# Gate and up biases of all experts loaded ahead, and their products over 32 rows with a repeated identity column

## The chip, the core and the metric

The kernel runs on one core of a Trainium2 chip. The core has a matrix engine (TensorE, PE in the profile, with a row PEld for its weight loads), three engines for elementwise work (VectorE, DVE; ScalarE, ACT; GpSimd, POOL), a SyncE (SP) that here issues all transfers, and 16 DMA engines that move the bytes from the chip's memory (HBM) to the on-chip buffer (SBUF). The metric is device time in microseconds (us), the median of several runs.

## The reference, cut to what matters

One layer of a hybrid block: a norm and one wide projection, two sequence mixers (a gated delta net and an RWKV-7 branch), a merge and an output projection, and then a mixture of experts (MoE) on 256 tokens, 32 experts, four of them for each token. The change lies in the MoE alone:

```python
def expert_block(args):
    xblk, e = args
    gu = xblk @ w_gu[e] + b_gu[e]                  # [tokens, 2048]: gate and up columns interleaved
    return _clamped_swiglu(gu) @ w_down[e] + b_down[e]

def _clamped_swiglu(gu):
    glu, lin = gu[..., ::2], gu[..., 1::2]
    glu = jnp.minimum(glu, SWIGLU_LIMIT)
    lin = jnp.clip(lin, -SWIGLU_LIMIT, SWIGLU_LIMIT)
    return glu * jax.nn.sigmoid(SWIGLU_ALPHA * glu) * (lin + 1.0)
```

All numbers are float32. `b_gu` is the gate and up bias, 32 experts by 2048 columns; `w_gu[e]` is 1024 by 2048 (8 MB), `w_down[e]` 1024 by 1024 (4 MB). So the experts' weights alone are 403 MB, and each is read once.

## The kernel before, in words

The program is written by hand, engine by engine, with semaphores between them. What stands first in an engine's code runs first; no scheduler changes the order. The mixers, the projections and the router take the first third of the time. After them the MoE runs over 16 **pairs** of experts.

**The weights.** SP loads each pair's weights in 12 **tiles** of 128 partitions by 16 KB (2 MB): 0 to 3 are gate and up weights of the pair's first expert, 4 to 7 those of the second, 8 and 9 the first expert's down weights, 10 and 11 the second's. Eight slots of SBUF hold them in turn (`weights`, L367 to L378). SP waits on `tiles_used`, which TensorE raises as it finishes with a tile, and then issues the load into the slot that came free. All loads of SP go through one hardware queue that the 16 DMA engines serve in the order of issue. The first four tiles are issued before the MoE begins, the next four once an earlier stage has let go of their slots.

**The gate and up biases.** `biases` (L380 to L387) is called after tile 3 and after tile 7 of each pair. For the first expert it loads the bias as two transfers of one partition by 4 KB, into partitions 64 and 96 of the constants' tile `cst`; for the second as one transfer of four partitions by 2 KB, into partitions 0, 32, 64 and 96 of `arena`.

**TensorE, for a pair.** `gates_of(q, ...)` (L980 to L1006) multiplies the up to 64 tokens of expert q with tiles 4q to 4q+3 (L994). Each product has a 64-column weight and 512 output columns, and the outputs go to partitions 0 to 63 and 64 to 127 in turn, so that two run side by side. Then four more products of the same shape add the bias (L1005): a row of ones, 1 partition by 64, times the bias row, 1 partition by 512. Expert 0's rows lie in two different groups of 32 partitions, expert 1's in four. Beside this TensorE gathers the next pair's tokens (`gather`, L976), transposes the activations (L1012), multiplies them with the down weights (`down_of`, L1025) and scatters the pair before into the sums (L968).

**VectorE, for a pair.** It copies the scatter matrix (L1839), takes the next pair's positions (L1840), makes the next selection matrices (`choose`, L1785 and L1786), and then, when the last bias product of an expert has signalled `brow_used`, clamps and multiplies (`activation`, L1816 to L1822).

Before the loop `gated_bias` (L962) adds the down biases of all tokens at once: their 32 rows, one for each expert, lie in partitions 0 to 31 of `cst`, loaded once (`bdn`, semaphore `moe_rows_in`). Two memsets of VectorE (L1801, L1802) and its copies of the first tokens (L1811) stand just ahead of the loop.

Of the kernel before, what the change touches and what calls it, by code (L numbers as in the profile page):

```python
# [20 lines left out]
ALU = mybir.AluOpType  # L21
# [3 lines left out]
P = 128  # L25
# [91 lines left out]
def hybrid_block(nc, A, slots=SLOTS):  # L117
    ctx = ExitStack()
    with ctx:
# [141 lines left out]
        brow0 = [cst[a:a + 1, K_M4 + P:K_M4 + P + 1024] for a in (64, 96)]  # L261
        brow1 = R[8][0:P:32, 512:1024]

        def bias_row(q, n):

            at = 32 * n if q else (64, 96)[n // 2]
            row = R[8][at:at + 1, 512:1024] if q else brow0[n // 2][:, 512 * (n % 2):512 * (n % 2 + 1)]
            return cst[at:at + 1, K_ONE:K_ONE + 64], row

# [52 lines left out]
        def _(sp):  # L322
# [57 lines left out]
            def biases(pair, e, q):  # L380

                sp.wait_ge(S("brow_used"), 2 * pair + q + 1)
                if q:
                    load(brow1, b_gu[bass.ds(e + 1, 1), :].rearrange("e (n f) -> (e n) f", n=4), "brow_in1")
                else:
                    for n in range(2):
                        load(brow0[n], b_gu[bass.ds(e, 1), 1024 * n:1024 * (n + 1)], "brow_in0")  # L387

# [17 lines left out]
            load(bdn, A["b_down"].rearrange("l e c -> (l e) c"), "moe_rows_in")  # L406
            load(nfb, A["norm_final"].rearrange("(a d) -> a d", a=1).partition_broadcast(P).rearrange("p a d -> p (a d)"), "moe_rows_in")
            for n in range(4):
                weights(0, 0, 0, n)
            biases(0, 0, 0)  # L410
            sp.wait_ge(S("pj_ready"), 12)

            def rest(pair, e, pp, n0=0):

                for n in range(n0, 12):
                    weights(pair, e, pp, n)
                    if n in (3, 7):
                        biases(pair, e, n // 4)
# [21 lines left out]
        def _(pe):  # L440
# [3 lines left out]
            for name, v in (("tiles_used", 8), ("brow_used", 2)):  # L444
                pe.sem_inc(S(name), v)
# [533 lines left out]
            def gates_of(q, pair, quad, pp):  # L979
# [18 lines left out]
                if q:  # L998
                    pe.wait_ge(S("brow_in1"), 16 * pair + 16)
                else:  # L1000
                    pe.wait_ge(S("brow_in0"), 32 * pair + 32)
                for n in (0, 2, 1, 3):
                    s = slice(64 * (n // 2), 64 * (n // 2) + 64)
                    one, row = bias_row(q, n)
                    ins = mm(ps[s, 4 + n % 2, :], one, row, start=False, stop=True, skip_group_check=True)  # L1005
                ins.then_inc(S("brow_used"), 1)  # L1006
# [46 lines left out]
            pe.wait_ge(S("moe_rows_in"), 32)  # L1053
# [341 lines left out]
        def _(dve):  # L1395
            V_ = nc.vector
            V = nc.vector
# [402 lines left out]

            V.memset(PgT[:, 1, :, :].rearrange("p c t -> p (c t)"), 0.0)  # L1801
# [11 lines left out]
            def activation(q, pair):  # L1813

                dve.wait_ge(S("brow_used"), 2 * pair + q + 3)
# [20 lines left out]
            def pair_of_experts(pair, e, pp):  # L1836

                dve.wait_ge(S("pt_ready"), pair + 1)
                V.tensor_copy(PgT[:, pp, :, :].rearrange("p c t -> p (c t)"), ps[:, 7, 0:T]).then_inc(S("pt_copied"), 1)  # L1839
                V.tensor_copy(cur, tab[:, bass.ds(e + 2, 2), :]).then_inc(S("cur_ready"), 1)  # L1840
                dve.wait_ge(S("cur_ready"), pair + 1)
                choose()

                activation(0, pair)
                take_tokens(2 * pair + 2, 1 - pp, 0)
                act_columns(0, pair)
                activation(1, pair)
                take_tokens(2 * pair + 3, 1 - pp, 1)
                act_columns(1, pair)
                take_output(0, pair, pp)  # L1850
                take_output(1, pair, pp)
# [18 lines left out]
            dve.wait_ge(S("moe_rows_in"), 32)  # L1870
# [88 lines left out]
```

## Time and profile before

| | |
|---|---|
| time, three runs | 1485.68 us median (1485.22 to 1487.2) |
| the profiled execution | 1486.95 us, its span 1485.2 us |
| busy share of the span | PE 95%, PEld 55%, DVE 34%, ACT 20%, POOL 12% |
| granted TensorE clock, mean | 0.995 of full speed |
| moved by DMA | 461.86 MB, 311 GB/s over the span |
| DMA from 594 us to 1448 us (slices 17 to 39 of 40) | 427 to 428 GB/s |

The MoE loop begins near 551 us of the span and ends near 1474 us. TensorE's busy share includes time in which its products overlap, and its waits for weights are short and many, so the 95% alone does not say whether TensorE or the transfers set the pace. That is read from the waits, from the rate of the transfers and from the rows further down.

### The profile page before, as it was taken

What the parts mean: (1) busy time and instruction counts of PE and PEld (TensorE: products, weight loads), DVE (VectorE), ACT (ScalarE), POOL (GpSimd) and SP (SyncE); (2) the same over time, 40 slices, a digit from 0 to 9 for tenths busy, and PEclk for the clock granted to TensorE, in tenths of its full rate; (3) what the DMA queues carried; (4) which work ended last, traced back from release to release, by engine and by line L of the source; (5) the groups of instructions that cost most, each with busy time, mean ns of one, the idle gap of its engine ahead of it and who ended that gap; (6) DMA issues with size and microseconds to landing.
All of it is one profiled execution on the core that took longest, in us unless ns stands there. A gap on an engine that the chain in (4) does not pass through costs nothing.

```text
span 1485.2 us, 22950 instructions
## 1 busy us (share of the span) xinstructions
PE 1413.5 (95%) x9884; PEld 818.1 (55%) x9884; DVE 505.6 (34%) x954; ACT 301.9 (20%) x483; POOL 181.4 (12%) x60
## 2 busy tenths in 40 slices
PE   9999999999999999999999999898898998998987
PEld 8999889998987973333333333333333333333332
DVE  3783227483805642222222222211222222112223
ACT  5676455341304111001001001000010010000101
POOL 5676531001005500000000000000000000000000
PEclk9999999999999999999999999999999999999999
DMA  7645430211028389999999999999999999999994
GB/s 242 185 157 156 129 114 3 86 31 53 8 83 286 112 364 402 427 427 428 427 427 427 428 428 427 427 428 427 428 427 428 427 428 427 428 428 427 427 427 198
DMA packets 78384, 461.86 MB, mean 311 GB/s; under 512 B 5489, under 2 KB 47985, under 8 KB 53618
## 3 DMA queue, kind: packets, MB, share of 16 engines
q1 hardware_dynamic: 78322, 460.95, 76.2%
q8 instruction: 49, 0.80, 0.2%
q14 instruction: 13, 0.11, 0.0%
HBM read 459.88 MB, written 1.05 MB: 310 GB/s over the span
## 4 chain that ended last, share of the span: by engine, by line
PE 66%; DMA 26%; DVE 5%; issue 1%; ACT 1%; SPq 0%; DVEq 0%
PE ps L994 22%; DMA ring<-in_w_gate_up 14%; DMA arena<-in_w_gate_up 12%; PE ps L673 5%; PE ps L1025 5%; PE ps L485 4%; PE ps L486 4%; PE ps L487 4%; PE ps L1005 2%; PE ps L612 2%; PE ps L620 2%; PE ps L968 2%; DVE arena L1822 1%; PE ps L1012 1%; PE ps L976 1%
## 5 line engine op out<-in xcount | busy, mean ns | idle before, releaser
L1379 ACT ACTIVATE arena<-arena 128x512 f32<-128x512 f32 x32 | 20.2, 630 | 849.3 <-DVE arena L1816 849.3
L994 PE MATMUL ps<-ring,arena 128*64 128x512 f32 x768 | 174.8, 601 | 16.2 <-DMA ring<-in_w_gate_up 16.2
L994 PE MATMUL ps<-scr,arena 128*64 128x512 f32 x768 | 171.1, 595 | 15.2 <-DMA scr<-in_w_gate_up 15.2
L1816 DVE TENSOR_SCALAR arena<-ps 128x512 f32<-128x512 f32 x32 | 22.1, 692 | 443.5 <-PE ps L1005 443.5
L485 PE MATMUL ps<-scr_r 128*128 128x256 f32 x448 | 129.8, 290 | 2.0 <-DVE scr_r L1419 2.0
L1892 POOL TENSOR_TENSOR ring_r<-ring,scr_r 128x2048 fp32r<-128x2048 f32 x26 | 120.1, 4623 | 66.2 <-ACT scr_r L1101 66.1
L486 PE MATMUL ps<-scr_r 128*128 128x256 f32 x448 | 126.7, 283 | 0.0
L487 PE MATMUL ps<-scr_r,ring_r 128*128 128x256 f32 x448 | 126.6, 283 | 0.0
L994 PE MATMUL ps<-arena 128*64 128x512 f32 x512 | 113.9, 594 | 12.5 <-DMA arena<-in_w_gate_up 12.5
L994 PEld LDWEIGHTS ps<-ring,arena 128*64 128x64 f32 x768 | 53.5, 138 | 128.9 <-issue 100.4
L994 PEld LDWEIGHTS ps<-scr,arena 128*64 128x64 f32 x768 | 54.6, 137 | 124.8 <-issue 108.7
L485 PEld LDWEIGHTS ps<-scr_r 128*128 128x128 f32 x448 | 85.7, 191 | 5.6 <-issue 3.3
L673 PE MATMUL ps<-arena,ring 128*128 128x256 f32 x384 | 86.1, 381 | 0.0
L486 PEld LDWEIGHTS ps<-scr_r 128*128 128x128 f32 x448 | 85.8, 192 | 0.4 <-issue 0.2
L487 PEld LDWEIGHTS ps<-scr_r,ring_r 128*128 128x128 f32 x448 | 85.8, 192 | 0.0
L994 PEld LDWEIGHTS ps<-arena 128*64 128x64 f32 x512 | 35.9, 137 | 88.7 <-issue 65.7
L976 PEld LDWEIGHTS ps<-arena 128*128 128x128 f32 x544 | 63.3, 191 | 27.1 <-issue 26.2
L673 PEld LDWEIGHTS ps<-arena,ring 128*128 128x128 f32 x384 | 71.9, 190 | 10.4 <-issue 1.1
L1833 DVE COPY arena<-ps 64x512 f32<-64x512 f32 x64 | 43.9, 686 | 97.6 <-PE ps L1025 97.2
L968 PE MATMUL ps<-arena 128*128 128x512 f32 x136 | 69.2, 594 | 1.5 <-DVE arena L1833 1.5
L976 PE MATMUL ps<-arena 128*128 128x128 f32 x544 | 69.7, 281 | 0.1
L1025 PE MATMUL ps<-arena 128*64 128x512 f32 x256 | 56.7, 594 | 0.9
(395 smaller groups left out, 1905.6 us busy)
## 6 DMA issues: line engine op xcount, KB each, us to landing
ring<-in_w_gate_up SPq DMA_DIRECT2D x48, 2048.0 KB, 32.0
scr<-in_w_gate_up SPq DMA_DIRECT2D x48, 2048.0 KB, 32.0
arena<-in_w_gate_up SPq DMA_DIRECT2D x32, 2048.0 KB, 33.5
ring<-in_w_down SPq DMA_DIRECT2D x24, 2048.0 KB, 35.9
scr<-in_w_down SPq DMA_DIRECT2D x24, 2048.0 KB, 35.8
ring<-in_w_in SPq DMA_DIRECT2D x37, 1024.0 KB, 5.2
arena<-in_w_down SPq DMA_DIRECT2D x16, 2048.0 KB, 35.9
ring<-in_proj_a SPq DMA_DIRECT2D x4, 1024.0 KB, 6.2
```

What stands on the lines that cost most here:

```text
L485: mm(out, wh, hTh[:, k, :], start=k == 0, stop=False)
L486: mm(out, wh, hTl[:, k, :], start=False, stop=False)
L487: ins = mm(out, wl, hTh[:, k, :], start=False, stop=k == KT - 1)
L612: ins = mm(cell(r, g, 0, q), M0[r, 4 * g + q, r], G[r, g, 0, q, :], start=True, stop=True)
L620: ins = mm(cell(r, 4 + g, 0, q), G[r, g, 1, q, :], WS[r, g, q, :], start=True, stop=True)
L673: ins = mm(ps[:, bank, T * (n // 2):T * (n // 2 + 1)], uw[f % 2][:, k, P * (n // 2):P * (n // 2 + 1)], src[:, k, :], start=k == 0, stop=k ...
L968: ins = mm(ps[:, bank, :], PgT[:, par_, c, :], ysb[:, par_, 512 * n:512 * (n + 1)], start=False, stop=last, skip_group_check=True)
L976: ins = mm(ps[:, 7, P * k:P * (k + 1)], H2[:, c, P * kk:P * (kk + 1)], Psel[:, c, :], start=c == 0, stop=c == NT - 1)
L994: ins = mm(ps[s, 4 + n % 2, :], xgT[:, pp, k, 64 * q:64 * q + 64], slot[:, 2048 * (k % 2) + 512 * n:2048 * (k % 2) + 512 * (n + 1)], start ...
L1025: ins = mm(ps[64 * n:64 * n + 64, 6 + q, :], actT[q][:, j, 64 * h:64 * h + 64], slot[:, 1024 * j + 512 * n:1024 * j + 512 * (n + 1)], star ...
L1833: ins = V.tensor_copy(ysb[64 * q:64 * q + 64, pp, 512 * n:512 * (n + 1)], ps[64 * n:64 * n + 64, 6 + q, :])
L1892: Q.tensor_tensor(uw_r[n % 4], uw[n % 4], high[n % 3].bitcast(F32), ALU.subtract).then_inc(S("low_ready"), 1)
```

## The change

All 32 experts' gate and up biases are loaded once, before the MoE, by two transfers of 32 partitions by 4 KB: columns 0 to 1023 into partitions 32 to 63 of `cst`, columns 1024 to 2047 into partitions 64 to 95, at the same columns as the down biases in partitions 0 to 31. `biases` and its semaphores are gone. To choose an expert's row, the product now goes over all 32 rows: the weight is 32 partitions by 64, each column the identity column of expert e, so that the result is the one bias row for all 64 tokens. VectorE makes a table once (`one_of`, the identity of 32 columns in partitions 32 to 63 and again in 64 to 95) and in each pair copies two of its columns, each repeated 64 times, into `chosen_row`. The products of both experts of a pair now lie in the same two groups of 32 partitions.

```diff
-        brow0 = [cst[a:a + 1, K_M4 + P:K_M4 + P + 1024] for a in (64, 96)]
-        brow1 = R[8][0:P:32, 512:1024]
...
+        gate_rows = [cst[a:a + 32, K_M4 + P:K_M4 + P + 1024] for a in (32, 64)]
+        one_of = R[3][:, 928:960]
+        chosen_row = R[3][:, 0:P].rearrange("p (q s) -> p q s", q=2)
...
-            def biases(pair, e, q):
-
-                sp.wait_ge(S("brow_used"), 2 * pair + q + 1)
-                if q:
-                    load(brow1, b_gu[bass.ds(e + 1, 1), :].rearrange("e (n f) -> (e n) f", n=4), "brow_in1")
-                else:
-                    for n in range(2):
-                        load(brow0[n], b_gu[bass.ds(e, 1), 1024 * n:1024 * (n + 1)], "brow_in0")
...
             load(bdn, A["b_down"].rearrange("l e c -> (l e) c"), "moe_rows_in")
+            for n in range(2):
+                load(gate_rows[n], b_gu[:, 1024 * n:1024 * (n + 1)], "moe_rows_in")
             load(nfb, A["norm_final"].rearrange("(a d) -> a d", a=1).partition_broadcast(P).rearrange("p a d -> p (a d)"), "moe_rows_in")
             for n in range(4):
                 weights(0, 0, 0, n)
-            biases(0, 0, 0)
...
                     weights(pair, e, pp, n)
-                    if n in (3, 7):
-                        biases(pair, e, n // 4)
...
-                if q:
-                    pe.wait_ge(S("brow_in1"), 16 * pair + 16)
-                else:
-                    pe.wait_ge(S("brow_in0"), 32 * pair + 32)
+                if q == 0:
+                    pe.wait_ge(S("row_chosen"), pair + 1)
                 for n in (0, 2, 1, 3):
                     s = slice(64 * (n // 2), 64 * (n // 2) + 64)
-                    one, row = bias_row(q, n)
-                    ins = mm(ps[s, 4 + n % 2, :], one, row, start=False, stop=True, skip_group_check=True)
-                ins.then_inc(S("brow_used"), 1)
+                    at = 32 * (1 + n // 2)
+                    ins = mm(ps[s, 4 + n % 2, :], chosen_row[at:at + 32, q, :], gate_rows[n // 2][:, 512 * (n % 2):512 * (n % 2 + 1)], start=False, stop=True, skip_group_check=True)
+                ins.then_inc(S("gates_ready"), 1)
...
-            pe.wait_ge(S("moe_rows_in"), 32)
+            pe.wait_ge(S("moe_rows_in"), 64)
             gated_bias(0)
...
+            then(V.tensor_tensor(one_of, cst[:, K_ID + 32:K_ID + 64], cst[:, K_ID + 64:K_ID + 96], ALU.add))
             V.memset(PgT[:, 1, :, :].rearrange("p c t -> p (c t)"), 0.0)
             V.memset(ysb[:, 1, :], 0.0).then_inc(S("y_copied"), 1)
...
                 V.tensor_copy(PgT[:, pp, :, :].rearrange("p c t -> p (c t)"), ps[:, 7, 0:T]).then_inc(S("pt_copied"), 1)
+                V.tensor_copy(chosen_row, one_of[:, bass.ds(e, 2)].unsqueeze(2).broadcast_to([P, 2, 64])).then_inc(S("row_chosen"), 1)
                 V.tensor_copy(cur, tab[:, bass.ds(e + 2, 2), :]).then_inc(S("cur_ready"), 1)
```

The order of the instructions changes on three engines. On SP, from the router's loads to the first pair's down weights, before:

```order
L324 DMA cst<-in_b_down 32x1024
L324 DMA cst<-in_norm_final 128x1024
L378 DMA ring<-in_w_gate_up 128x4096 x2
L378 DMA arena<-in_w_gate_up 128x4096 x2
L324 DMA cst<-in_b_gate_up 1x1024 x2
L378 DMA scr<-in_w_gate_up 128x4096 x3
L378 DMA ring<-in_w_gate_up 128x4096
L324 DMA arena<-in_b_gate_up 4x512
L378 DMA ring<-in_w_down 128x4096 x2
```

and at the same place in the changed kernel (its lines have moved up by six):

```order
L318 DMA cst<-in_b_down 32x1024
L318 DMA cst<-in_b_gate_up 32x1024 x2
L318 DMA cst<-in_norm_final 128x1024
L372 DMA ring<-in_w_gate_up 128x4096 x2
L372 DMA arena<-in_w_gate_up 128x4096 x2
L372 DMA scr<-in_w_gate_up 128x4096 x3
L372 DMA ring<-in_w_gate_up 128x4096
L372 DMA ring<-in_w_down 128x4096 x2
```

The two one-row loads and the four-row load have gone from between the tiles, here and in each later pair, and two loads of 32 rows stand ahead of the first tile. On VectorE, from the number of passes (`passes`) to the selection matrices of the first pair in the loop, before:

```order
L1799 CAST passes<-arena 1x1 [waits dve_step]
L1801 MEMSET arena 128x256
L1802 MEMSET arena 128x1024
L1811 TENSOR_TENSOR arena<-ps,small 128x512 [waits xg_ready] x2
...
L1839 COPY arena<-ps 128x256 [waits pt_ready]
L1840 ISA
L1840 COPY arena<-arena 128x8
L1785 TENSOR_SCALAR arena<-cst,arena 128x64 [waits cur_ready]
```

and in the changed kernel:

```order
L1781 CAST passes<-arena 1x1 [waits dve_step]
L1783 TENSOR_TENSOR arena<-cst 128x32
L1784 MEMSET arena 128x256 [waits dve_step]
L1785 MEMSET arena 128x1024
L1794 TENSOR_TENSOR arena<-ps,small 128x512 [waits xg_ready] x2
...
L1822 COPY arena<-ps 128x256 [waits pt_ready]
L1823 ISA
L1823 COPY arena<-arena 128x128
L1824 ISA
L1824 COPY arena<-arena 128x8
L1767 TENSOR_SCALAR arena<-cst,arena 128x64 [waits cur_ready]
```

One operation (L1783) has come ahead of the memsets, once, and one copy (L1823) into each pair ahead of the positions and the selection matrices. TensorE keeps its order; its wait for a bias load (`brow_in0`, `brow_in1`) has become one for `row_chosen`, at the first expert of a pair alone.

## Rows read from the trace of the kernel before

**Rows 1.** The page's slices: GB/s moved in 40 equal slices of the span.
```profile
GB/s 242 185 157 156 129 114 3 86 31 53 8 83 286 112 364 402 427 427 428 427 427 427 428 428 427 427 428 427 428 427 428 427 428 427 428 428 427 427 427 198
```

**Rows 2.** Stretches: start and end, length, busy times, granted clock, DMA share, GB/s.
```profile
core 0: us, PE busy (x) PEld busy (x) DVE busy (x) ACT busy (x) POOL busy (x), PEclk, DMA share, GB/s
552.00:557.00 5.00, 5.00 (x18) 1.46 (x16) 0.21 (x1) 0.00 (x0) 0.00 (x0) 0.70 0.02 7
...
1014.40:1429.84 415.44, 381.51 (x1806) 140.75 (x1806) 93.03 (x182) 26.79 (x28) 0.00 (x0) 1.00 1.01 428
```

**Rows 3.** TensorE in order of time, one pair: start, length, line, [idle before, releaser].
```profile
1004.65 3.65 PE L994 MATMUL ps<-ring,arena 128*64 128x512 f32 x16 [0.87 <-DMA ring<-in_w_gate_up]
...
1014.44 3.65 PE L994 MATMUL ps<-arena 128*64 128x512 f32 x16 [1.25 <-DMA arena<-in_w_gate_up]
1018.03 1.93 PE L1005 MATMUL ps<-cst 1*64 1x512 f32 x8
...
1038.57 1.09 PE L1005 MATMUL ps<-arena,cst 1*64 1x512 f32 x8
...
1059.20 3.65 PE L994 MATMUL ps<-scr,arena 128*64 128x512 f32 x16 [1.04 <-DMA scr<-in_w_gate_up]
...
1064.00 3.65 PE L994 MATMUL ps<-scr,arena 128*64 128x512 f32 x16 [0.78 <-DMA scr<-in_w_gate_up]
```

**Rows 4.** Transfers' packets in one pair, 1014.40 to 1073.75 us.
```profile
DMA packets 1752, 25.38 MB, mean 428 GB/s; under 512 B 198, under 2 KB 198, under 8 KB 204
```

**Rows 5.** DMA issues of the span: count, KB each, median us from issue to landing.
```profile
ring<-in_w_gate_up SPq DMA_DIRECT2D x48, 2048.0 KB, 32.0
...
cst<-in_norm_final SPq DMA_DIRECT2D x1, 512.0 KB, 4.7
cst<-in_b_gate_up SPq DMA_DIRECT2D x32, 4.0 KB
...
arena<-in_b_gate_up SPq DMA_DIRECT2D x16, 8.0 KB
```

**Rows 6.** SP's queue in order of time after 528 us: start, length, line, transfer.
```profile
556.43 4.28 SPq L378 DMA_DIRECT2D ring<-in_w_down  x2
...
588.16 0.58 SPq L324 DMA_DIRECT2D cst<-in_b_gate_up  x2
```

**Rows 7.** The chain that ended last, 538 to 640 us: start, length, engine, line.
```profile
538.01 0.24 DVE arena L1767
...
545.69 0.56 DVE arena L1811
...
546.28 2.05 PE ps L976 x16
...
551.10 5.28 PE ps L994 x16
...
571.25 1.05 DVE arena L1822
...
590.75 0.86 PE ps L968 x2
...
625.57 1.05 DVE arena L1822
```

**Rows 8.** The same chain in the last pair.
```profile
1429.88 3.65 PE ps L994 x16
1433.54 1.89 PE ps L1005 x8
...
1454.09 1.02 PE ps L1005 x8
...
1466.52 7.10 PE ps L1025 x32
```

**Rows 9.** VectorE in order of time, same pair as rows 3.
```profile
1063.26 0.42 DVE L1839 COPY arena<-ps 128x256 f32<-128x256 f32 x1 [3.66 <-PE ps L987]
...
1065.12 0.31 DVE L1786 TENSOR_SCALAR arena<-cst,arena 128x64 f32<-128x64 f32 x1
```

More of the change, by code:

```diff
@@ L260, in hybrid_block @@
         bdn = cst[0:32, K_M4 + P:K_M4 + P + 1024]
-        brow0 = [cst[a:a + 1, K_M4 + P:K_M4 + P + 1024] for a in (64, 96)]
-        brow1 = R[8][0:P:32, 512:1024]
[L264 to L268, printed above, removed]
+        gate_rows = [cst[a:a + 32, K_M4 + P:K_M4 + P + 1024] for a in (32, 64)]
+        one_of = R[3][:, 928:960]
+        chosen_row = R[3][:, 0:P].rearrange("p (q s) -> p q s", q=2)
         nfb = cst[:, K_M4 + P + 1024:K_M4 + P + 2048]
@@ L441, in _ @@
             mm, tr = nc.tensor.matmul, nc.tensor.transpose
-            for name, v in (("tiles_used", 8), ("brow_used", 2)):
+            for name, v in (("tiles_used", 8),):
                 pe.sem_inc(S(name), v)
@@ L1813, in activation @@
             def activation(q, pair):
-                dve.wait_ge(S("brow_used"), 2 * pair + q + 3)
+                dve.wait_ge(S("gates_ready"), 2 * pair + q + 1)
                 V.tensor_scalar(v2(glu), fl(0), GLU_LIMIT, None, ALU.min).then_inc(S("glu_ready"), 1)
@@ L1869, in _ @@
                 V.tensor_tensor(o, ps[:, q, :], o, ALU.add).then_inc(S("x2_ready"), 1)
-            dve.wait_ge(S("moe_rows_in"), 32)
+            dve.wait_ge(S("moe_rows_in"), 64)
             for c in range(NT):
```

## The prediction

> **What bounds the kernel now.** I read the slices first, to find the stretch that the change touches: from the 17th slice to the 39th the transfers move 427 or 428 GB/s in every one [rows 1]. A rate that flat over 850 us is a limit, not a chance. Then TensorE in order of time, for one pair [rows 3]: before each of the first tiles of a pair it sits idle for about 1 us and what ends the wait is a weight load, although TensorE's busy share is 95%. Consecutive tiles start 4.90 us apart ((1014.44 - 1004.65) / 2), while the 16 products on one take 3.65 us. So TensorE waits for the stream of weights. How fast TensorE would be alone is seen at the start, where eight tiles lie ready: the first expert's activation ends a pair apart at 571.25 and 625.57, 54.32 us [rows 7]. Seven later pairs take 415.44 us, 59.35 us each, at full clock [rows 2]. TensorE is some 5 us per pair faster than the transfers.
>
> Third, whether the small bias loads are part of those 59.35 us. The stream of tiles alone would need 12 x 4.895 = 58.74 us, so 0.61 us per pair are something else. The packets give a second view [rows 4]: in one pair there are just six packets between 2 and 8 KB, the two of 4 KB and four of 2 KB of the bias loads. Each such packet is one piece and so occupies one of the 16 engines while the others go on with weights. And in these 59.35 us the engines moved 25.38 MB, while a pair uses up 12 x 2.097 + 0.016 = 25.18 MB. Most engines are thus ahead of need and running further ahead: their own period is 59.35 x 25.18 / 25.38 = 58.88 us. The tile is only there when its slowest engine has brought its share, and the slowest takes about 0.5 us longer per pair (0.47 on this average, 0.50 if one engine of 16 lags and 15 lead).
>
> **The change part by part.** *The loads that go.* 32 transfers of 4 KB and 16 of four rows by 2 KB [rows 5], three per pair. What they cost the stream per pair: 0.61 us by the tiles' spacing, 0.5 by the bytes. A third bound is what one engine must carry: 427 / 16 = 26.7 GB/s, so 4 KB take 0.153 us and 2 KB 0.077; two of the one and one of the other on the same engine are 0.38 us, and all six packets on one engine 0.61. I take 0.5, between the ends 0.38 and 0.61. Nothing is added to the queue inside the loop, so this term cannot be a loss. How many pairs count: the queue runs dry at 552 to 557 us [rows 2], since all eight slots are full until TensorE frees the first (SP issues the next tile at 556.43), and whatever is loaded before that is free; the first bias load behind it is that of the second pair, at 588.16 [rows 6]. At the other end the last wait for a weight that leads to the end is tile 3 of the last pair, at 1429.88 [rows 8]; from there TensorE works without a break, and the biases loaded later delay nobody. That is 14 pairs: 14 x 0.5 = 7.0 us gained, ends 5.3 and 8.5.
>
> *How a page puts it.* The Trainium skill (DMA: Bandwidth & Descriptors, "Why a DMA increments its semaphore by 16 and not by 1") says that a load issued by SP is split over as many engines as divide its slowest dimension, the lowest-numbered ones first, so a one-row load always meets the same single engine. By it the two 4 KB packets and one of the 2 KB packets pile up on that engine, the 0.38 us above. The six single packets [rows 4] agree with the splitting; which engine it is no row here shows.
>
> *The products.* The first expert's four take 1.93 us, its rows in two groups of 32 partitions, so two at a time; the second's take 1.09, its rows in four groups, four at a time [rows 3]. In the changed kernel both experts' rows lie in two groups. So the second expert's products become as long as the first's: 1.89 - 1.02 = 0.87 us more on TensorE per pair, by the chain's lengths [rows 8]. In the later pairs this lies beside TensorE's waits for weights (1.04 + 0.78 + about 1.25 twice, 4.3 us per pair). In the early ones TensorE has no such wait and releases its slots 0.87 us later; but a tile takes 32 us from issue to landing [rows 5], 4.9 of them its own, so the queue stays filled. Without that cover it would be 16 x 0.87 = 13.9 us. In the last pair there is no wait after tile 3, so 0.87 us stand on the path once. That a row of 32 partitions takes longer than a row of one is not shown by the trace; the ends are 0 (four at a time still) and each alone, as long as the one 128-column product that a scatter takes, 0.86 us [rows 7]. I take the row nearest in form, 1.89.
>
> *The wait for the chosen row.* VectorE's copy of 128 x 128 stands behind L1839 and ahead of eight selection operations. By L1839 (128 x 256, 0.42 us) I estimate 0.3 us. The last of those operations starts at 1065.12 [rows 9]; the first bias product of that pair is due one period after 1018.03, at 1077.4, and the gather that needs the matrices right behind it. So 12 us cover 0.3; without them it would be 16 x 0.3 = 4.8 us. Queued behind the copy are only the selections.
>
> *The table, once.* The addition of 128 x 32 stands ahead of the memsets, and there VectorE is on the path: L1811 ends, the gather starts at 546.28, and the loop at 551.10 [rows 7]. The nearest row is the 128 x 64 addition, 0.24 us; with its own wait I take 0.25, ends 0 and 0.56. This delays TensorE's first release of a slot, and with it the whole stream.
>
> *The two loads ahead.* 256 KB at 428 GB/s are 0.6 us, ahead of the first tile; even as long as the norm's 4.7 us to landing [rows 5] they would end before 552 us in the stretch in which the queue would otherwise be dry for 5 us [rows 2]. Nothing; without that cover 0.6 us once. SP's 48 issues fall away where SP waits for slots anyway: nothing.
>
> **The sum.** -7.0 + 0.25 + 0.87 = -5.9 us. The profiled execution took 1486.95 us (span 1485.2), so it would take 1481.1; the median of the three runs is 1.27 us lower, and from it comes 1485.68 - 5.9 = 1479.8 us. Its own range, from -8.5 + 0 + 0.87 to -5.3 + 0.56 + 0.87, is 1478.1 to 1481.8, and the runs lie up to 1.5 us from their median.
>
> **The rivals.** *One engine carries little more than its bytes.* Then 0.38 us per pair are gained and the other 0.2 stay, as part of what the tiles themselves take: 14 x 0.38 = 5.3, net -4.2, 1481.5 us. For it: it is what the packets on one engine add up to. Against it: both measured excesses are larger. The page's rule above leads here.
>
> *The small loads are hidden anyway.* The extra 0.5 us per pair would then be the stream's own, say from its change of slots, and only the costs stay: +1.1, 1486.8 us. For it: the mean rate is 427 to 428 GB/s in all slices, with no dent. Against: the dent would be on one engine in 16, and 0.2 MB per pair moved ahead of need have to come from somewhere.
>
> *The bias products no longer run side by side.* If 32-row products take their turns at 0.86 us each, a pair's eight take 6.9 instead of 2.91, and TensorE alone needs 54.32 + 3.97 = 58.29 us per pair. That decides the end from (1473.6 - 551.3) / 16 = 57.6 us on, since TensorE begins with eight tiles in hand; here the loop ends at 551.3 + 16 x 58.29 = 1483.9, against 1466.52 + 7.10 = 1473.6 now [rows 8], and the time is 1485.68 + 10.3 = 1496.0 us, slower. Against it: the one-row products overlap by the groups that they lie in, and so should these. The Trainium skill (TensorE: Matmul & The Clock Gate, "Part 3: Packing small matmuls") says that products in distinct groups of 32 rows run concurrently; by it the second expert loses half its concurrency and no more, as forecast, 0.87 us.
>
> **Chances.** Forecast 0.69, the engine's bytes alone 0.16, hidden anyway 0.10, no longer side by side 0.05. The first two are faster by more than 0.2% (3 us, about what a measurement of this kernel can tell): 0.85. Within it 0.10, slower 0.05. The range for 8 in 10 holds the first two and the runs' spread, 1477.2 to 1483.0.
>
> **What would show it.** A pair's period near 58.85 us in the middle of the loop, with the bytes moved in it equal to what it uses, and tile 3 of the last pair some 6.8 us earlier. Both L1005 groups at 1.9 us, and TensorE's waits shorter by about 1.4 us per pair. The loop's start 0.25 us later. I am wrong if the period stays at 59.3 (the loads were hidden), or if TensorE no longer waits for weights (the products have become the bound).

## The result and the profile after

The change makes the kernel 0.27% faster. Timed in turn with the kernel before, it takes 1482.75 us against 1487.2 (17 runs each); the ratio is 0.9973, with an interval of 0.9966 to 0.998, so 3.0 to 5.1 us less (the two medians are 4.45 us apart; the ratio and its interval are used from here on). The forecast, 1479.8 against 1485.68, is a ratio of 0.9960: direction and size are near, but 5.9 us lie outside the interval. The profiled executions show the same picture, 1482.19 us against 1486.95, their spans 1480.4 against 1485.2, 4.8 us less.

The page's slices of the changed kernel are those of [rows 1], GB/s in 40 slices:

```profile
GB/s 243 185 158 152 134 114 3 86 31 43 18 71 300 95 388 382 426 428 426 429 427 428 429 426 429 427 428 429 427 428 428 428 429 426 429 428 428 429 426 240
```

The plateau of 426 to 429 GB/s is still there: the transfers still set the pace, and what can have changed is how many bytes ride in them and when the last one that matters arrives. The two stretches of [rows 2], the second again from one tile 3 to that of seven pairs later (length, busy times of the engines, granted clock, DMA share, GB/s):

```profile
552.00:557.00 5.00, 5.00 (x20) 1.48 (x18) 0.13 (x1) 0.00 (x0) 0.00 (x0) 0.72 0.06 26
1012.52:1424.32 411.80, 385.89 (x1806) 143.86 (x1806) 93.87 (x189) 26.78 (x28) 0.00 (x0) 1.00 1.01 428
```

Seven pairs take 411.80 us instead of 415.44: 58.83 a pair instead of 59.35, 0.52 less, at the same 428 GB/s. The packets of one pair, 1012.48 to 1071.33 us, against [rows 4]:

```profile
DMA packets 1728, 25.17 MB, mean 428 GB/s; under 512 B 192, under 2 KB 192, under 8 KB 192
```

No packet between 2 and 8 KB is left, and what is moved in a period is what a pair uses, 12 x 2.097 = 25.17 MB: no group of engines gains on another any more. TensorE in the pair of [rows 3], start and length, line, and in brackets the idle time before and what ended it:

```profile
1012.52 3.65 PE L978 MATMUL ps<-arena 128*64 128x512 f32 x16 [1.24 <-DMA arena<-in_w_gate_up]
1016.11 1.93 PE L987 MATMUL ps<-cst,arena 32*64 32x512 f32 x8
...
1036.56 1.93 PE L987 MATMUL ps<-cst,arena 32*64 32x512 f32 x8
...
1061.55 3.65 PE L978 MATMUL ps<-scr,arena 128*64 128x512 f32 x16 [0.74 <-DMA scr<-in_w_gate_up]
```

Both experts' bias products now take 1.93 us, and TensorE still waits for weights ahead of the tiles. In the seven pairs its idle time is 411.80 - 385.89 = 25.91 us instead of 33.93, 1.15 us less in a pair.

The chain of waits at the start of the loop and in the last pair, as [rows 7] and [rows 8]:

```profile
544.20 0.11 DVE arena L1783
...
546.36 2.05 PE ps L960 x16
...
551.18 5.28 PE ps L978 x16
...
1424.36 3.65 PE ps L978 x16
1428.01 1.89 PE ps L987 x8
...
1448.47 1.86 PE ps L987 x8
...
1461.74 7.10 PE ps L1007 x32
```

The loop starts 0.08 us later than before (551.18 against 551.10), tile 3 of the last pair 5.52 earlier (1424.36 against 1429.88), the second expert's products take 0.84 longer (1.86 against 1.02), and the last down product starts 4.78 earlier. Row by row that is -5.52 + 0.84 = -4.68, the whole difference but for 0.1 us. On SP, beside [rows 6], the ninth tile is issued at

```profile
556.50 4.28 SPq L372 DMA_DIRECT2D ring<-in_w_down  x2
```

0.07 us later than before. So the end can be cut in three for every kernel: the ninth tile's issue; from there the **stretch** to tile 3 of the last pair, whose end the weights set; and the **tail** from there to the end of the span, which TensorE sets. Before: 556.43 + 873.45 + 55.32. After: 556.50 + 867.86 + 56.04. The stretch gave 5.6 us where 7.0 were forecast, and the tail took 0.72 back.

### The profile page after: what moved, and what is told of

It reads as the page before. It is cut to its first block, busy times and chain, and to the rows that moved or that the text cites. A ratio compares the mean times of both kernels' runs of the same rounds, so it can differ in the third digit from the quotient of the medians.

```text
span 1480.4 us, 22832 instructions
## 1 busy us (share of the span) xinstructions
PE 1424.3 (96%) x9884; PEld 824.5 (56%) x9884; DVE 507.8 (34%) x971; ACT 301.7 (20%) x483; POOL 181.3 (12%) x60
## 3 DMA queue, kind: packets, MB, share of 16 engines
HBM read 459.88 MB, written 1.05 MB: 311 GB/s over the span
## 4 chain that ended last, share of the span: by engine, by line
PE 69%; DMA 24%; DVE 5%; issue 1%; ACT 1%; SPq 0%; DVEq 0%
PE ps L978 23%; DMA ring<-in_w_gate_up 12%; DMA arena<-in_w_gate_up 11%; PE ps L1007 6%; PE ps L657 5%; PE ps L469 4%; PE ps L470 4%; PE ps L471 4%; PE ps L987 3%; PE ps L596 2%; PE ps L952 2%; PE ps L604 2%; DVE arena L1805 1%; PE ps L994 1%; PE ps L960 1%
## 5 line engine op out<-in xcount | busy, mean ns | idle before, releaser
L978 PE MATMUL ps<-arena 128*64 128x512 f32 x512 | 113.9, 594 | 10.4 <-DMA arena<-in_w_gate_up 10.4
L978 PEld LDWEIGHTS ps<-ring,arena 128*64 128x64 f32 x768 | 55.1, 138 | 118.9 <-issue 102.2
L987 PE MATMUL ps<-cst,arena 32*64 32x512 f32 x256 | 61.8, 600 | 0.0
```

What stands on the lines that cost most here:

```text
L978: ins = mm(ps[s, 4 + n % 2, :], xgT[:, pp, k, 64 * q:64 * q + 64], slot[:, 2048 * (k % 2) + 512 * n:2048 * (k % 2) + 512 * (n + 1)], start ...
L987: ins = mm(ps[s, 4 + n % 2, :], chosen_row[at:at + 32, q, :], gate_rows[n // 2][:, 512 * (n % 2):512 * (n % 2 + 1)], start=False, stop=Tru ...
```

## The experiments

What was open: the period fell by as much as forecast, 0.52 us in a pair, and 14 pairs of that are 7.2 us; where are the other 1.7? The bias products' starts, before and after, tell from where on the gain grows. In the first five pairs in the loop TensorE has tiles in hand and the changed kernel falls back by about 0.8 us a pair, up to 3.24 (784.43 against 787.67). Then the stream sets the pace and it is earlier by 0.88 (899.33 against 898.45), 1.41, 1.92, and so on by 0.51 a pair to 5.53. Drawn back to the second pair, that line starts with a debt of about 1.7 us (5.53 - 14 x 0.517).

Two explanations were tried. In the first the 16 engines each have a lag of their own at the end of the queue, these **lie side by side**, and the slowest sets the end: the small loads had made one engine about 7 us late, others were 1 to 2 us late for other reasons, and with the loads gone those are what is late next. The largest lag counts. In the second something that the change brings, such as TensorE's later releases of slots in the early pairs, costs the stream 1.7 us, and this **adds** to whatever the loads cost. The expectations call the first A and the second B. Those of e1 to e4 give the time of the last tile 3 itself, counted from a ninth tile at 556.5; less 556.5 they are stretches, and as stretches they are compared here, since the ninth tile's own time differs from execution to execution.

The runs, all from their profiled execution but for the last column (times in us; the stretch is worked out from SP's row of the ninth tile and the chain's row of the last tile 3, the period from the last two such tiles, of the first profiles before and after from seven pairs):

| kernel | ninth tile issued | last tile 3 | stretch | period | span | timed ratio to before |
|---|---|---|---|---|---|---|
| before | 556.43 | 1429.88 | 873.45 | 59.35 | 1485.2 | |
| before again (e6) | 554.96 | 1428.81 | 873.85 | 59.37 | 1484.1 | |
| after | 556.50 | 1424.36 | 867.86 | 58.83 | 1480.4 | 0.9973 (0.9966 to 0.998) |
| after again (e5) | 554.16 | 1422.71 | 868.55 | 58.84 | 1478.7 | 0.9975 (0.9962 to 0.9989) |
| e1, four groups | 553.76 | 1420.88 | 867.12 | 58.83 | 1475.3 | 0.9955 (0.9942 to 0.9969) |
| e2, half a gather twice | 556.82 | 1425.63 | 868.81 | 58.83 | 1482.6 | 0.9983 (0.9973 to 0.9993) |
| e3, one idle load | 556.40 | 1425.65 | 869.25 | 58.82 | 1481.8 | 0.9975 (0.9964 to 0.9986) |
| e7, two idle loads | 556.29 | 1428.58 | 872.29 | 59.24 | 1485.4 | |
| e4, three idle loads | 555.32 | 1428.96 | 873.64 | 59.37 | 1485.1 | 1.001 (1.0001 to 1.002) |
| e8, the three spread | 554.34 | 1424.70 | 870.36 | 58.92 | 1480.8 | 0.9985 (0.9976 to 0.9994) |
| e9, sixteen once | 554.88 | 1425.54 | 870.66 | 58.84 | 1481.6 | |
| e10, loop unrolled twice | 557.66 | 1434.22 | 876.56 | 58.83 to 60.38 | 1490.3 | |

Rows without a ratio are one execution each. All diffs are against the changed kernel.

**e4, the loads put back without a use.** The three loads of a pair are issued where they were, into unused rows, with SP's and TensorE's waits that belong to them; the products stay as changed.

```diff
+            def idle_loads(pair, e, q):
+                sp.wait_ge(S("gates_ready"), 2 * pair + q + 1)
+                if q:
+                    load(spare1, b_gu[bass.ds(e + 1, 1), :].rearrange("e (n f) -> (e n) f", n=4), "x_in1")
+                else:
+                    for n in range(2):
+                        load(spare[n], b_gu[bass.ds(e, 1), 1024 * n:1024 * (n + 1)], "idle_in0")
...
                     weights(pair, e, pp, n)
+                    if n in (3, 7):
+                        idle_loads(pair, e, n // 4)
```

> The changed kernel with all three small loads of each pair put back as idle loads (two of one row by 4 KB, one of four rows by 2 KB, same places in the queue as before; no product uses them). Theory A (lag on one engine, counted beyond 1.5 us): the period of a pair goes from 58.84 back to 59.35 us, tile 3 of the last pair from 1424.3 to 1429.8, span 1485.9: the loads explain the whole gain, and the kernel is slower than before by the 0.9 us of its products. Theory B (loads count in full): tile 3 at 1431.4, span 1487.5. Theory C (gain from elsewhere): tile 3 stays near 1424.3.

The last tiles of the stream, in the chain of waits:

```profile
1369.59 3.65 PE ps L992 x16
...
1428.96 3.65 PE ps L992 x16
1432.62 1.89 PE ps L1004 x8
```

The stretch is back at 873.64, between the two profiles of the kernel before (873.45 and 873.85), and so is the period. A had said 873.3 (1429.8 - 556.5), B 874.9. The loads are the whole gain of the stretch: nothing else in the change speeds up the stream, and the longer products in the early pairs, which e4 has too, do not slow it by 1.7 us that add to the loads. With the loads in, the change's own costs are left, and the kernel is slower than before, by 0.01% to 0.2%.

**e3 and e7, one and two of them.** As e4, with one, or both, of the 4 KB loads of the first expert and none for the second:

```diff
+                if q:
+                    pass
+                else:
+                    for n in range(1):     # e7: range(2)
+                        load(spare[n], b_gu[bass.ds(e, 1), 1024 * n:1024 * (n + 1)], "idle_in0")
```

> The changed kernel with one idle load of one row by 4 KB per pair put back after tile 3 (into a spare row; no product uses it). One such packet takes its engine 0.17 us with its completion write (a third of the 0.51 us per pair that went with the three loads), 14 pairs 2.4 us. Theory A (standing lag of about 1.5 us on another engine): the loads' engine first has to catch up with the slowest one, so tile 3 of the last pair moves from 1424.3 by only 0.8 us, to 1425.1. Theory B (loads count in full from the second pair on): 1426.7. Theory C (a load costs the queue nothing, the gain came from elsewhere): 1424.3.

> The changed kernel with two idle loads of one row by 4 KB per pair. Each takes its engine about 0.17 us, 14 pairs 4.8 us. From the issue of the ninth tile to the last pair's tile 3, against 867.9 in the changed kernel, 869.3 with one such load and 873.7 with all three: Theory A (counted beyond a standing lag of about 1.5 us): 871.1. Theory B (counted in full): 872.7.

The same rows of the chain, of e3:

```profile
1366.83 3.65 PE ps L993 x16
...
1425.65 3.65 PE ps L993 x16
```

its first expert's bias products in the seventh and in the last pair:

```profile
899.79 1.93 PE L1003 MATMUL ps<-cst,arena 32*64 32x512 f32 x8
...
1429.24 1.93 PE L1003 MATMUL ps<-cst,arena 32*64 32x512 f32 x8
```

and the chain of e7:

```profile
1369.34 3.65 PE ps L993 x16
...
1428.58 3.65 PE ps L993 x16
```

Two loads make the period 59.24, 0.41 us longer. One does not lengthen it: the nine pairs from 899.79 to 1429.24 take 58.83 us each, as with no load at all, and e3's timed ratio is that of the changed kernel. The packet records (told of below) show why one is less than half of two: a single 4 KB load holds its engine for 0.16 us; behind two in a row the weight packet that follows takes 0.71 instead of 0.61, so that the two cost about 0.43.

Worked out with 0.17 a load, the expectations settled little by themselves: e3's stretch, 869.25, lies between A's 868.6 and B's 870.2, and e7's 872.29 between 871.1 and 872.7. With the measured prices 14 pairs are 2.3 us in e3 (0.16 a pair), 5.7 in e7 (0.41) and 7.3 in e4 (0.52). Added to the mean of the two profiles of the changed kernel, 868.2, they would give 870.5, 873.9 and 875.5; measured are 869.25, 872.29 and 873.64, so the sum is too high by 1.3 to 1.9 us. Lags side by side fit better: about 866.2 plus the larger of the loads' lag and the standing lag (2.6, 2.1 and 2.0 us in the table below) is 868.8, 871.9 and 873.5. In e3 another engine stays the latest to the end, 2.6 us against the loads' 2.3, so the load is hidden and no pair grows.

**e2, TensorE slower.** Half of the second gather of a pair is done twice, 1.09 us more on TensorE:

```diff
                 pe.wait_ge(S("xg_copied"), 2 * pair + 3)
+                gather_again(1)
                 gather(1)
```

> The changed kernel with half of the second gather of each pair done twice on TensorE (the same result written twice), about 1.0 us more on TensorE per pair, which then needs 56.2 us alone. Theory A (standing lag of a DMA engine): TensorE is still faster than the stream, so tile 3 of the last pair stays at 1424.3 us and only the end moves, by the 1.0 us of the last pair; span 1481.4. Theory B (late release of slots early in the loop costs the stream): another microsecond per pair releases every early slot later still, tile 3 moves by 1.3 us or more, span 1482.7 or more.

The chain of e2, tile 3 and the added half gather in the last pair:

```profile
1425.63 3.65 PE ps L985 x16
...
1451.61 1.09 PE ps L968 x8
```

The period is unchanged, so TensorE hides 1.09 us more in a pair, as it hid the 0.84. The stretch is 868.81, 0.95 above one profile of the changed kernel and 0.26 above the other. A had said 867.8, B 869.1 or more, so it lies nearer B, and at tile 3 itself B's figure (1425.6 or more) was reached. It does not show B all the same: the latest DMA engine was 2.4 us late in this execution, and less that the stretch is the changed kernel's within 0.2 (table below). The tail shows most of the price, 1482.6 - 1425.63 = 56.97 against 56.04.

**e8, the same bytes on all engines.** The three loads of e4 as 16 rows each, of 256 B twice and 512 B:

```diff
-        spare = [cst[a:a + 1, K_M4 + P:K_M4 + P + 1024] for a in (96, 97)]
-        spare1 = R[8][0:P:32, 512:1024]
+        spare = [cst[96:112, K_M4 + P + 64 * a:K_M4 + P + 64 * a + 64] for a in range(2)]
+        spare1 = R[8][32:48, 512:640]
```

> The changed kernel with the three small loads of each pair put back as idle loads of the same bytes, but each cut into 16 rows (256 B, 256 B and 512 B a row), so that all 16 engines take a small piece of each. Theory A (what cost time was one engine carrying whole loads): each engine has three short packets and three completion writes more per pair, which I put at about 0.1 us, 14 pairs 1.3 us: from the issue of the ninth tile to the last pair's tile 3 869.2 us, a pair's period 58.94. Rival D (a load in the queue costs the stream some 0.17 us wherever its bytes go): 873.7 as with the whole rows, period 59.35.

Packets in one pair of e4:

```profile
DMA packets 1755, 25.36 MB, mean 427 GB/s; under 512 B 202, under 2 KB 202, under 8 KB 208
```

and of e8:

```profile
DMA packets 1823, 25.17 MB, mean 427 GB/s; under 512 B 272, under 2 KB 288, under 8 KB 288
```

Bytes, count of loads and place are the same, but the single packets of 2 to 8 KB are gone and there are 86 small ones more, and the period is 58.92 instead of 59.37. The waits of SP and TensorE are those of e4. So the cost is not that of a load in the queue or of the waits on it, which would have left the period at 59.35; it is that of the one engine that carries it. The stretch, 870.36, is 1.2 above expectation; its slowest engine's lag is 2.8 us in the records told of below, larger than in the two profiles of the changed kernel, and 866.2 + 2.8 + 14 x 0.09 = 870.3. The Trainium skill (DMA: Bandwidth & Descriptors, "Why a DMA increments its semaphore by 16 and not by 1") has the number of engines follow from the slowest dimension, as the largest number up to 16 that divides it: 16 rows go to 16 engines, one row to one. The two rows of packets agree with it.

**e9, a lag made once.** Sixteen one-row loads of 4 KB, all behind tile 3 of the second pair, and none after.

```diff
+                if n == 3:
+                    for a in range(16):
+                        load(cst[96 + a:97 + a, K_M4 + P:K_M4 + P + 1024], b_gu[a:a + 1, 0:1024], "x_in1")
```

> The changed kernel with 16 idle loads of one row by 4 KB once, after tile 3 of the second pair, and none later: 16 x 0.17 to 0.21 us = 2.7 to 3.4 us on one DMA engine, at 608 us. Runs so far fit a stretch from the issue of the ninth tile to the last pair's tile 3 of 866.4 us plus the lag of the slowest engine, 1.5 to 2.4 us in the changed kernel as it is. Theory A (a lag taken once stands to the end, and only the largest counts): 869.1 to 869.8 us, a pair's period late in the loop 58.83 as without the loads. Theory B (lags add up): 870.9 to 871.6. Theory E (an engine that is behind catches up within the 850 us that follow): 867.9 to 868.8, as without the loads.

The chain of e9, the last two pairs' tile 3:

```profile
1366.70 3.65 PE ps L983 x16
...
1425.54 3.65 PE ps L983 x16
```

The period is that of the changed kernel, and the end is 2.1 to 2.8 us later all the same: a lag made near 600 us is still there 800 us later. In this run an engine that had fallen behind did not catch up while every engine had work queued. Between the two explanations the forecasts do not decide: 870.66 lies between them (869.1 to 869.8 and 870.9 to 871.6). But the loads cost more than was put in. In the records the sixteen hold their engine from 597.36 to 601.08 us, and the weight packet behind takes 0.98 us instead of 0.61: 4.1 us in all. With that size side by side gives 866.2 + 4.1 = 870.3, adding 868.2 + 4.1 = 872.3, and the first is near.

**Engine by engine.** The packet records of a trace give when each of the 16 engines ends its last weight packet. This is worked out from the records and shown by no view. How long after the third-earliest engine (most lie close to it) the latest ones end, these lags added up over all engines, and the stretch less the largest lag, in us:

```
kernel          largest lags            all added   stretch - largest
before           7.5  5.7  1.6  1.5       23.6        865.94
before again     7.9  6.0  1.9  1.8       26.9        865.94
after            1.7  1.6  1.6  1.2        8.2        866.19
after again      2.3  1.6  1.6  1.4       10.2        866.23
e1               1.8  1.8  1.7  1.4       10.0        865.33
e2               2.4  1.7  1.7  1.4       11.2        866.41
e3               2.6  2.3  2.1  1.7       14.9        866.62
e7               6.4  3.6  2.1  1.7       20.1        865.92
e4               7.6  5.7  2.0  1.7       26.9        866.01
e8               2.8  2.1  2.0  1.8       13.2        867.52
e9               4.1  2.0  1.9  1.8       15.1        866.54
e10             10.3  7.9  7.9  7.8       64.3        866.27
```

In e8 all engines carry the small pieces, 14 x 0.09 = 1.3 us; less these it is 866.3. So the last column moves from 865.3 to 866.6, while the stretch moves by 9.4. In the two profiles of the kernel before, one engine is 7.5 and 7.9 us late, about 14 pairs of 0.52: the lag that the term of 7.0 us stands for was there. A second engine is late too where there are two or three loads in a pair (3.6 to 6.0 us); it is never the last, and why it lags was not tried. With both gone an engine that is 1.7 to 2.3 us late is the last.

What moves in the last column leaves little for the second explanation. TensorE's early pairs take 53.4 us in e1, 54.3 before, 55.1 after and 56.0 in e2, and the column has 865.3, 865.9, 866.2 and 866.4. Some tenths of a microsecond between before and after may be TensorE's later releases; e1 alone is lower by 0.9.

The standing lag has one source that the records show. In the loop of every kernel but e10 four packets of 16 KB of the instruction queue run between 564 and 649 us. One takes about 1.05 us on its engine, and the weight packet behind it mostly 1.1 instead of 0.61, so a fetch costs its engine about 1.5 us. As far as engines that run in step can be told apart, most of those that served one end 1.4 to 1.8 us late. Why the latest of an execution is up to 1 us later than that stays open.

**e10, more instruction fetches.** The loop of TensorE and VectorE is written out for four pairs instead of two, with the same work:

```diff
-                with pe.Fori(0, NE // 4) as i:
-                    for pp in range(2):
-                        pair_of_experts(NE // 2 * b + 2 * i + pp, NE // 4 * b + i, pp)
+                with pe.Fori(0, NE // 8) as i:
+                    for u in range(2):
+                        for pp in range(2):
+                            pair_of_experts(NE // 2 * b + 4 * i + 2 * u + pp, NE // 4 * b + 2 * i + u, pp)
```

> The changed kernel with the loops of TensorE and VectorE unrolled to four pairs of experts an iteration (twice the code, the same work and order). In the changed kernel four packets of 16 KB of the instruction queue run in the first pairs of the loop, and the engines that serve them stay behind. Theory A (the standing lag is mostly that of instruction fetches): some eight such packets instead of four between 556 and 1430 us, and the stretch from the ninth tile to the last pair's tile 3 at 867.9 to 869 if they fall on different engines, up to 870.5 if two fall on the same. If the fetches do not matter: the same 867.9 to 868.8 whatever their number, and no link between engines that served one and engines that end late.

The page's third part for 556 to 1430 us (packets, MB, share of the engines), of the changed kernel:

```profile
q8 instruction: 4, 0.07, 0.0%
```

and of e10:

```profile
q8 instruction: 36, 0.59, 0.3%
```

In e10 also the tile behind the longer of two waits of TensorE:

```profile
776.89 5.35 PE L978 MATMUL ps<-ring,arena 128*64 128x512 f32 x16 [2.39 <-issue]
```

and e10's chain, each pair's tile 3:

```profile
1195.82 3.65 PE ps L978 x16
...
1256.19 3.65 PE ps L978 x16
...
1315.01 3.65 PE ps L978 x16
...
1373.84 3.65 PE ps L978 x16
...
1434.22 3.65 PE ps L978 x16
```

I had expected some 8 fetches; there are 36, and the stretch is 8 to 9 us longer than in the changed kernel. Two pairs of these four take 58.82 and 58.83 us, the other two 60.37 and 60.38. The 0.52 MB more are 1.2 us of the stream's rate, so bytes are not the price. In two places TensorE waits for nothing that the profile shows, presumably its own instructions: 2.39 us ahead of 776.89 and 1.97 ahead of 1005.44, and the 16 products behind each take 5.35 us instead of 3.65. The table shows which of the two made the time: the latest engine ends 10.3 us late, and the stretch less that is 866.27, as in the other kernels. So the 8 to 9 us are the engines' lags, and the two waits add nothing that shows. The lags fit the fetches: over all engines they add up to 56 us more than in the changed kernel, and to the end of the weights there are 34 fetches more, 51 us at 1.5 each. That is one profile. The Trainium skill (Runtime: NRT & Kernel Launch, "Instruction fetch mechanics") calls the cost of crossing a block of instructions mostly hidden, and counts branches as a reason to unroll fully where possible. Here the run differs: with the DMA engines full, the loop unrolled to four pairs takes 1492.06 us against 1482.19 (one execution each), and full unrolling was not run.

**e1, four groups and the table off the path.** The bias columns as four pieces in four groups of 32 partitions, each group with its own copy of the identity column, its four loads ahead of the fifth tile, and the table made earlier, while VectorE waits.

```diff
-        gate_rows = [cst[a:a + 32, K_M4 + P:K_M4 + P + 1024] for a in (32, 64)]
+        gate_rows = [R[8][32 * n:32 * n + 32, 512:1024] for n in range(4)]
...
             sp.wait_ge(S("pj_ready"), 12)
+            for n in range(4):
+                load(gate_rows[n], b_gu[:, 512 * n:512 * (n + 1)], "gate_rows_in")
...
-                    at = 32 * (1 + n // 2)
+                    at = 32 * n
...
+            then(V.tensor_reduce(one_of, cst[:, K_ID:K_ID + P].rearrange("p (g e) -> p e g", g=4), AX.X, ALU.add))
```

> The changed kernel with the bias rows of all experts in four groups of 32 partitions (four loads of 32 rows by 2 KB ahead of the fifth tile) for both experts of a pair, so that all eight products can run four at a time; the table of identity columns is made while VectorE waits for the positions. The changed kernel had tile 3 of the last pair at 1424.3 us and a span of 1480.4 us, 1.3 us less gained at tile 3 than the sum said. Theory A (a standing lag: once the small loads are gone the slowest DMA engine is one that served an instruction fetch early in the loop, some 1.5 us behind the rest): tile 3 of the last pair at 1424.3, less the 0.1 us of the table; both product groups 1.0 us instead of 1.9; the end 1.8 us earlier than in the changed kernel, span 1478.6. Theory B (late release: TensorE, 0.84 us slower per pair while it lives off the eight tiles, releases slots later and the stream loses 1.3 us there): tile 3 at 1423.0 or less, span 1477.3 or less. Theory C (four groups do not help products of 32 rows): span 1480.3.

The chain of e1, the loop's start and the last pair's tile 3 and bias products:

```profile
550.14 3.58 PE ps L978 x16
...
1420.88 3.65 PE ps L978 x16
1424.53 1.06 PE ps L988 x8
...
1444.17 1.02 PE ps L988 x8
```

Both experts' products take a little over 1 us, four at a time, so 32-row products overlap by groups as one-row products do. Against e5, whose loop also starts with 3.58 us, the ninth tile is issued 0.4 us earlier, the stretch is 1.4 shorter and the tail 1.6 (54.4 against 56.0). The tail fits the products (2 x 0.83). A had said a stretch of 867.7, B 866.5 or less, and 867.12 lies between; the end at 1475.3 meets B's figure (1477.3 or less), but 2.7 us of that are the earlier ninth tile. The stretch may in part be chance, since the changed kernel's two profiles differ by 0.7; in part it may be TensorE's earlier releases, as the table's 865.33 suggests. This run does not part the two. At 0.9955 this version is the fastest of all that were run, 1480.25 us against 1486.29; its interval touches that of the changed kernel.

**e5 and e6, the two kernels once more.** No edit.

> The changed kernel once more, for the spread of its own parts from one execution to the next. Measured from the issue of the ninth tile (the first that waits for a slot, 556.5 us in the first profile) to the last pair's tile 3, 867.9 us. Theory A (standing lag of the slowest DMA engine, set by single-engine work early in the loop): this stretch varies by about 1 us between executions, 867.4 to 869. Theory B (late release of slots by TensorE, which repeats exactly): 867.9 within 0.2.

> The kernel before once more. From the issue of the ninth tile to the last pair's tile 3 it was 873.5 us. Theory A: the engine of the small loads is so far behind (7 us) that the lag of the others doesn't show unless it falls on the same engine: 873.3 to 873.7, or up to 1.5 more. Theory B: 873.5.

The stretch repeats within 0.7 and 0.4 us, and e5's ratio is that of the first timing. In e5, 868.55 is within A's 867.4 to 869 and outside B's 867.9 within 0.2; in e6, 873.85 is 0.15 above A's narrow range, within its wider one, and 0.35 from B's 873.5. The ninth tile's issue moves by 1.5 to 2.3 us from execution to execution, for reasons that are not the change's, since each two are one kernel (one of them in the last section).

## Why the prediction came out as it did

- **What bounds the kernel: right.** The plateau, the waits for weights and TensorE's spare time are as read; e2 added 1.09 us to each pair without touching the period.
- **What a pair loses to the small loads: right.** 0.5 us were taken between 0.38 and 0.61; the period fell by 0.52, and e4 brought it back. The reading that most engines ran ahead was right too: the bytes of a period equal those used in it now (in the records two engines lagged, by 7.5 and 5.7 us, and not one). The engine's bytes alone (0.38) were too little: two 4 KB loads cost 0.41 a pair rather than 0.31, all three 0.52.
- **How many pairs: 14, right for the lag; what it is worth: wrong. This is the step that failed.** The term -7.0 took the whole lag of one engine as gain. The lag was there, 7.5 to 7.9 us at the end, but the gain is only the distance to the engine that is late next, and that one was 1.7 to 2.3 us late already. Measured: -5.6 in the first pair of profiles, and -5.3 (868.55 - 873.85) in the second; this term alone puts the sum outside the interval of the timing. For the last wait and the table the prediction asked what is late next; for the slowest engine it did not. Its 0.2 MB per pair moved ahead were read as 15 engines equally ahead of one, which the rows could not show.
- **The early pairs: right in the cover, as far as the runs tell.** TensorE falls back by about 0.8 us a pair there, up to 3.24, and e4, with the same products, shows the stretch of the kernel before. Without the cover 13.9 us had been named; the engines' table leaves some tenths.
- **The tail: right.** 0.87 forecast, 0.84 for the products and 0.72 for the tail measured. The second expert's products lost half of their overlap and no more, and the rival in which the eight take turns is refuted by 1.86 us for four.
- **The table: 0.25 forecast, 0.08 measured** at the loop's start. Its row in the chain is 0.11 us, but the loop's start lies anywhere from 549.6 to 551.2 us in the four profiles of the two kernels, so a term of this size can't be told from one profile. The wait for the chosen row and the two loads ahead cost nothing that shows, as said.
- **TensorE's waits: 1.15 us shorter in a pair, where 1.4 were said.**

By profiles: +0.07 - 5.59 + 0.72 = -4.8, against the forecast's -5.9; the timed -4.0 with its interval holds the former and not the latter. The rival that was nearest in time, 1481.5, was near by luck: it had the period fall by 0.38, and the period fell by 0.52.

What stays open: how much of the standing 1.7 to 2.3 us is instruction fetches. One fetch costs its engine about 1.5 us in the records, and e10 shows that many of them slow the stream; a kernel without any was not run. The rest may be the engines' uneven start behind the dry stretch at 552 to 557 us, which no run varied by itself.

## What to carry to other kernels

A stream over many engines ends with its slowest engine, so a small load on one engine delays every tile behind it as soon as that engine is the slowest, and spreading the load or doing it ahead gives that back. What it gives back is not the engine's lag but the distance to the next-slowest: before pricing such a step, rank all the engines' ends, not only the average against the one. And where the transfers are full, whatever else uses the engines, the program's own instructions too, is paid in waits.

## What was not expected of the hardware

- **The start of the loop has two speeds.** In 552 to 557 us the granted clock was 0.70 and 0.84 in the two profiles of the kernel before, 0.72 and 1.00 after, 0.69 in e2, 0.89 in e9 and 1.00 elsewhere: in some executions TensorE stood at 1.2 GHz for a part of this stretch, in others at 2.4 throughout. In the changed kernel's profile it had been busy at full clock until 551 us, with no pause above 0.45 us in the 12 us before. The loop's first 16 products then take 5.28 us or 3.58. These 1.7 us go into the ninth tile's issue. They are most of the 2.3 us between the two profiles of the changed kernel (5.28 and 3.58); the two of the kernel before, both 5.28, differ by 1.5 us that arise ahead of the loop (551.10 and 549.64).
- **A lag on one engine stays.** 16 loads of 4 KB at 597 to 601 us are still seen as 2.1 to 2.8 us at 1425 us (e9).
- **Two small loads in a row cost an engine more than their bytes:** 0.41 us a pair for two of 4 KB (e7), where the rate's share is 0.31. One alone holds its engine for 0.16 us in the records, near its share of 0.153.
- **Instruction fetches ride on the same engines as the weights:** 36 of 16 KB instead of 4, about 1.5 us on one engine each, and a stretch 8 to 9 us longer (e10).
